# Hybrid attention and gated DeltaNet block: three own-feature steps ahead of the triangle levels, more gate pieces behind the recursion

**Profiler page.** How to read it: one execution, slowest core, us unless ns; L and a number is a source line. 1 busy time by engine, 2 the same in 40 slices (tenths; PEclk the granted TensorE clock), 3 DMA queues, 4 the chain that set the end, 5 groups by cost and what they waited for, 6 DMA issues and landing times.

```text
span 456.2 us, 7542 instructions; the slowest of 8 cores (447.0 to 456.2 us)
## 1 busy us (share of the span) xinstructions
PE 424.7 (93%) x2885; PEld 365.3 (80%) x2885; DVE 336.2 (74%) x515; ACT 269.5 (59%) x463; POOL 23.2 (5%) x52
## 2 busy tenths in 40 slices
PE   5999999999999689999999899999998999998892
PEld 2769999999988489999999778777676888886671
DVE  2934987687898861447686698478988999878694
ACT  3933585982130334423214799766787867767595
POOL 1000100422000054000000000000000000000000
PEclk9799999999999959999999999999999999999897
DMA  7973481211115121153531999779999999999921
GB/s 192 335 170 119 80 200 47 70 41 30 47 47 184 47 93 57 40 185 99 192 106 46 330 312 338 253 222 352 299 309 309 302 327 347 334 311 342 339 82 46
DMA packets 24228, 86.45 MB, mean 189 GB/s; under 512 B 2784, under 2 KB 3072, under 8 KB 23808
## 3 DMA queue, kind: packets, MB, share of 16 engines
q1 hardware_dynamic: 21312, 76.38, 50.4%
q10 hardware_dynamic: 2096, 6.96, 5.7%
q0 software_dynamic: 784, 2.62, 3.1%
HBM read 84.89 MB, written 0.54 MB: 187 GB/s over the span
## 4 chain that ended last, share of the span: by engine, by line
PE 56%; DVE 21%; DMA 8%; ACT 6%; DVEq 4%; issue 4%; ACTq 1%; SPq 0%
PE acc L1439 12%; PE acc L1663 10%; DMA raw<-blocks 6%; PE six L1439 6%; PE six L1498 5%; PE six L1663 4%; DVE w L612 4%; PE acc L1428 3%; DVE kvb L1081 3%; DVE wl L612 3%; PE acc L1435 3%; DVE Y L1221 2%; DVE solved L1218 2%; DMA x_sb<-x_t 2%; PE six L1561 2%
## 5 line engine op out<-in xcount | busy, mean ns | idle before, releaser
L612 DVE TENSOR_TENSOR w<-raw,w 128x1024 fp32r<-128x1024 f32 x60 | 72.0, 1222 | 14.3 <-ACT w L608 11.0
L608 ACT ACTIVATE w<-raw 128x1024 fp32r<-128x1024 f32 x60 | 61.8, 1054 | 28.3 <-DMA raw<-blocks 16.0
L612 DVE TENSOR_TENSOR wl<-raw,wl 128x1024 fp32r<-128x1024 f32 x54 | 64.0, 1220 | 4.3 <-ACT wl L608 4.2
L1439 PE MATMUL acc<-h_new,w 128*128 128x320 f32 x376 | 63.9, 320 | 0.0
L608 ACT ACTIVATE wl<-raw 128x1024 fp32r<-128x1024 f32 x54 | 54.5, 1055 | 7.7 <-DMA raw<-blocks 6.9
L1439 PEld LDWEIGHTS acc<-h_new,w 128*128 128x128 f32 x376 | 58.0, 194 | 0.1
L1663 PE MATMUL acc<-wl,hT 128*128 128x512 f32 x204 | 49.6, 394 | 2.0 <-DVE wl L612 1.1
L1663 PEld LDWEIGHTS acc<-wl,hT 128*128 128x128 f32 x204 | 37.8, 188 | 11.4 <-issue 1.6
L755 ACT ACT_TABLE_LOAD x19 | 24.4, 1283 | 16.0 <-PE six L1551 6.1
L1081 DVE SCALAR_TENSOR_TENSOR kvb<-convin,params,kvb 128x1024 f32<-128x1024 f32 x24 | 30.8, 1285 | 1.8
L1439 PE MATMUL six<-h_new,w 128*128 128x320 f32 x184 | 29.5, 311 | 0.0
(11 more groups left out here) (256 smaller groups left out, 746.1 us busy)
## 6 DMA issues: line engine op xcount, KB each, us to landing
raw<-blocks SPq DMA_DIRECT2D x130, 512.0 KB, 9.3
x_sb<-x_t SPq DMA_DIRECT2D x8, 512.0 KB, 11.2
raw_own<-blocks SPq DMA_DIRECT2D x6, 512.0 KB, 4.8
bias<-bias ACTq DMA_DIRECT2D x4, 640.0 KB, 7.4
aT_all<-masks ACTq DMA_DIRECT2D x1, 2048.0 KB, 15.9
aT_all<-gc_rows POOLq DMA_DIRECT2D x1, 2048.0 KB, 16.4
gains<-gains ACTq DMA_DIRECT2D x1, 1536.0 KB, 13.5
Lc<-aT_all POOLq DMA_DIRECT2D x16, 32.0 KB, 1.9
```

The costliest lines, as they stand in the source:

```text
L608: nc.scalar.activation(w_part(n, 0), raw_block(n), ACT.Copy).then_inc(hi_made, 1)
L612: nc.vector.tensor_tensor(w_part(n, 1), raw_block(n), w_part(n, 0).bitcast(f32), ALU.subtract).then_inc(lo_made, 1)
L1439: last = mm(bank_of(j)[:, :job.width], w_part(n, a)[:, part * P:(part + 1) * P], h, start=(first and a + b == 0), stop=(end and a == 1))
```

**Timings so far.**

- time, median of 3 runs: 456.85 us (455.07 to 457.69)
- profiled execution, span of the slowest core: 456.2 us (all cores: 447.0 to 456.2)
- PE busy: 424.7 us (93%)
- DVE busy: 336.2 us (74%)
- ACT busy: 269.5 us (59%)
- low part of one weight block on DVE (L612): 1222 ns
- HBM read: 84.89 MB

**Task.**

```python
proj = h @ w_in          # q|k|v of A, q|k|v of B, z, beta, decay, gates a|b
y_a = chunked_band_attention(q_a, k_a, v_a, rel_bias)
c = silu(causal_depthwise_conv(conv_in, conv_w))      # q, k, v of B
...
sol = lax.linalg.triangular_solve(eye + a_mat, rhs, left_side=True,
                                  lower=True, unit_diagonal=True)
...
def step(state, inp):    # over the chunks, in order
    w = u_c - jnp.einsum('bhld,bhvd->bhlv', wk_c, state)
    o = gam_c[..., None] * jnp.einsum('bhld,bhvd->bhlv', q_c, state) \
        + jnp.einsum('bhts,bhsv->bhtv', p_c, w)
    state = jnp.exp(gl_c)[..., None, None] * state + jnp.einsum('bhlv,bhld->bhvd', w, kd_c)
    return state, o
...
merged = gate_a * (y_a @ w_branch_a) + gate_b * (y_b @ w_branch_b)
x = x + merged @ w_out
h = rmsnorm(x, g_ffn)
gu = h @ w_gate_up
x = x + (silu(gu[..., :D_FF]) * gu[..., D_FF:]) @ w_down
x = x + sigmoid(rmsnorm(x, g_ple) @ w_ple_gate) * (p @ w_ple_proj)
return rmsnorm(x, g_final)
```

**Modification.** The levels start at step 32 in place of 29 and the recursion at 35 in place of 32; "back" stays at step 28. So conv_q 0 and the first key job of A (8 + 8 pieces, steps 29 to 31) are multiplied between the last value tile and the first level. At "back" VectorE makes the low parts due by then before the transposes, not after. The gate pieces before attention become 16 in six steps (2, 3, 3, 2, 3, 3), and the attention slots share out the other 16. ScalarE empties z inside the loop and the gates that ended by then behind it.

```diff
-LAST_STEPS = 3
+LAST_STEPS, LAST_PIECES = 6, 2 * KT
...
     gates = [(j, i) for j in range(Z_JOB + 1, len(JOBS)) for i in range(KT)]
     for u in range(LAST_STEPS):
-        steps.append(gates[KT * u // LAST_STEPS:KT * (u + 1) // LAST_STEPS])
-    gates = gates[KT:]
+        steps.append(gates[LAST_PIECES * u // LAST_STEPS:LAST_PIECES * (u + 1) // LAST_STEPS])
+    gates = gates[LAST_PIECES:]
...
-LEVELS0 = 29
+LEVELS0 = 32
+BACK = 28
 RECURSION0 = LEVELS0 + 3
...
-    put(LEVELS0 - 1, "back")
+    put(BACK, "back")
...
                 for j in ended_before(step):
-                    if EMPTIED_BY_ACT[j] and JOBS[j].kind != "tile":
+                    if JOBS[j].kind == "z":
                         gate(j)
             table("exp_and_others")
+            for step in range(ATTENTION0):
+                for j in ended_before(step):
+                    if JOBS[j].kind == "gate":
+                        gate(j)
...
             for step in range(ATTENTION0):
+                if step == BACK:
+                    ahead.to(weights_by(step - 1))
                 for name, n in STAGES[step]:
```

**Effect.** Run time went up by 2.1%.

The changed kernel takes 465.52 us (465.16 to 466.47) against 457.01 us before in the same session: ratio 1.0207, 95% interval 1.0181 to 1.0233. It is 8.5 us slower. The profiled execution's slowest core spans 463.4 us, and all cores lie between 458.2 and 463.4. In some executions of these kernels the cores of one die, or of both, run some per cent longer at a lower granted clock, and all times and ratios here leave those executions out.

What follows compares the result with a forecast made beforehand. VectorE was taken to bound the kernel up to the inverse, nearly full DMA engines its end. Of 9 to 10 us net before the levels end, 7 to 8 would reach the end: 449.0 us, range 445.0 to 453.5.

Steps and rivals of the forecast that it cites:

- The wait for the inverse would be filled: Between last value tile and levels: conv_q 0 and key 0 fill TensorE's 5.5 us wait; inverse about 1.2 us later.
- the half clock behind it avoided: Behind the inverse: remaining idle time is too short to bring the low clock, worth about another 5 us.
- The eight gate pieces only move work: Before the attention scores: eight more gate pieces (about 5.5 us) stand there, eight fewer between them; that only moves work.
- The DMA hole of 290 to 300 us: In 290 to 300 us, DMA share 0.49 because slots were taken: this hole gives up to 5 us.
- The stream would start 3 to 4 us earlier: Weight stream at the kernel's end: transfers start full rate some 3 to 4 us earlier.
- The strongest way to the other side: Recursion's thinly covered end: idle TensorE falls to half clock where the stream begins, DMA-bound tail returns nothing; about 459 us.

**Why the prediction was wrong.**

The forecast was 449.0 us, 8 us faster; the kernel became 8.5 us slower (465.5 against 457.0, ratio 1.0207). **The main cause is the eight gate pieces that were moved ahead of the attention scores.** With them put back and the rest of the change kept, the ratio was 1.0047; moved alone in the kernel before, they made it 1.0122. That these pieces cost the time is shown by the two runs; through which waits they do so is shown in part.

- *The wait for the inverse would be filled (5.5 us) and the half clock behind it avoided (about 5 us), 9 to 10 us by the end of the levels.* The mechanism is right: TensorE's wait went from 5.5 to 0.4 us and the granted clock stayed at 1.00 where it had been 0.5. The inverse came 0.7 us later in the median core; 1.2 was forecast. The size was read from the slowest core. Only two cores ran at the low clock for about 10 us behind the wait; the other six did for 4 to 5.5 us, worth about half of that (an estimate from the matmuls that took 3.82 us at the low clock and 1.95 at the full one). In the median core the levels ended at 197.0 us, not 197.4, with sixteen more pieces of own features done (5.5 us at the full clock), so about 6 us were won there.

- *The eight gate pieces only move work.* This is the step that failed most dearly: moved alone, they cost 5.5 us. They put 3.4 us ahead of the scores, and the attention slots, with eight pieces fewer, took 37.7 us, not less than the 37.5 before. Gate pieces are work on weight blocks of 512 KB, and the loads of blocks 32 and up wait for the recursion's last queries (the matmuls called kq here), just ahead of the scores. In the changed kernel the same pieces also raise what ScalarE must have copied by the scores from block 37 to block 41. ScalarE works in order: it stood behind block 41, which was copied at 275.1 us, with the emptying of gate 1 and the first exponential behind it. TensorE waited 10.1 us for a bank though its own next block was there, and took the next 6 us at a granted clock near 0.5. From the first scores to the first branch product it took 44.2 us in place of 37.5 in the median core, with a third fewer gate pieces in it. The Trainium skill (Perfetto Trace Analysis, Tensor Engine Instruction) says that ScalarE's and VectorE's execution queues are strictly first in, first out; the trace agrees, neither the gate nor the exponential passed the three copies that waited for DMA. The wait is not the whole loss: with a look-ahead that grows by one block a step it vanished, and the kernel still took 462.3 and 463.1 us, about 3 us back of 8.5. TensorE then lost time behind attention (157.4 us to the end in place of 153.7). And the pieces moved alone cost their 5.5 us with a wait of 2.2 us only.

- *The DMA hole of 290 to 300 us (DMA share 0.49) would give up to 5 us back.* The hole, the time in which the DMA engines were not full late in the attention slots, grew from 7.3 to 10.4 us in the median core. Transfers were full through TensorE's standstill and stopped behind it, at a share of 0.35 in 300 to 310. With the eight gate pieces put back it was 2.8 us, 4.5 us smaller, so this term was near for that half of the change alone.

- *The stream would start 3 to 4 us earlier.* It started later: kq came 89.1 us behind the inverse, not 84.5, and at 248.6 us, not 242.4, in the median core. In the new order ten more pieces of z and the gates stand ahead of kq, about 7.5 us (an estimate from the 3.01 us of four of them), against the some 6 us won at the inverse. On top of that come two waits: z and the first gate pieces now stand beside tiles 6 and 7 of the recursion, their low parts are made by VectorE behind the state and residual updates, and TensorE waited 1.7 and 2.6 us for them, on three of eight cores with a lower clock behind it. With these blocks scheduled two earlier the stretch was 86.0 us. A later start is paid for in part: holding the stream by about 5.5 us in the kernel before cost 3.4 us. With the gate pieces put back kq was as late (248.5 us), and the smaller hole made up for most of it.

- *The strongest way to the other side* was named as TensorE falling to half clock where the stream begins, at 459 us. It did fall there, but not through thin cover of the recursion: with only eight gate pieces in the six steps ahead of the scores, a thinner cover still, the kernel was within 0.8% of before. The named outcome had the right place and the wrong cause, and it was priced at about 2 us where 8.5 came.

What stays open: how the moved pieces cost 5.5 us where the long wait is absent; the larger DMA hole (9.9 us against 7.3) goes with it, and no run separates the two. The two halves measured alone (1.2% for the gates, 0.5% for the rest) add up to 1.7% of the 2.1%, and their intervals are wide enough to hold the difference. That the later kq lengthens the wait behind block 41 would fit (with two loads moved ahead of kq it was 4.2 to 7.8 us, not 8.8 to 11.1), but the time of that run could not be told from the changed kernel's, and this part is argued, not shown. In the profiled executions the slowest core moved less than the median core (7.2 against 11.0 us): before, the slowest core was one of the two with the long low clock, and reached kq 5 us behind the median core; after, no core had that handicap. That this is the whole of the difference was not tested.

**What to carry to other kernels.**

Before filler work is moved to an earlier place, ask what each piece consumes and what its old place was bound by: here eight pieces on streamed blocks cost 5.5 us where the stream had just begun, and the slots that they left became no shorter. Where an engine works in order and also copies blocks ahead for others, nothing that another engine waits for, such as emptying a bank, should stand behind a copy of a block that is not needed yet (10.1 us here). A look-ahead rule tied to "what has been begun" silently changes when work is moved, so read its value at the step where the first dependent instruction stands (here 41 in place of 37). Read a gain on several cores: the half clock that the forecast counted lasted 10 us on two cores and half as long on the other six.

**What the runs showed beyond that.**

TensorE stood still from 268.2 to 278.3 us, and the granted clock was 0.57, 0.50 and 0.57 in the three stretches of 5 us from 270 on and 1.00 in the next. Behind the 5.5 us wait in the kernel before it was 0.53 and 0.50, so filling one such hole and opening another gives the low clock back at the new place.

A shorter wait need not show in the time: taking the 10.1 us wait away returned about 3 us, and shortening it to 4.2 to 7.8 us nothing that can be measured. With the gates put back, the 5.5 us wait for the inverse and the half clock behind it were gone, kq came 6.1 us later than before, and the kernel stood at 1.0047.

VectorE holds TensorE up in the same way as ScalarE: with gate 1 emptied earlier, TensorE waited 4.1 us on the slowest core for a step on the scores that stood behind the low part of a block it did not need yet.
